# Expert rounds of a mixture-of-experts step: both passes side by side, gates applied to the outputs

### Which function is being tuned?

```python
def _moe(h, p):
    ...
    _, idx = lax.top_k(jnp.where(exp_mask, biased, MASK_NEG), TOP_K)
    w = jnp.take_along_axis(scores, idx, axis=1)
    w = w / jnp.sum(w, axis=-1, keepdims=True) * ROUTED_SCALE
    routed = _routed_experts(xt, idx, w, p["exp_w1"], p["exp_w3"], p["exp_w2"])
    shared = (jax.nn.silu(xt @ p["sh_w1"]) * (xt @ p["sh_w3"])) @ p["sh_w2"]
    return (routed + shared).reshape(bsz, L, D)

def _routed_experts(xt, idx, wts, w1, w3, w2):
    ...
        xb = x_pad[rows]
        return (jax.nn.silu(xb @ w1[e]) * (xb @ w3[e])) @ w2[e]
    ...
    return jax.ops.segment_sum(out * row_gate[:, None], row_token, num_segments=T + 1)[:T]
```

### What was edited?

Both gate/up stretches of a round now stand side by side, then the turns, transposes, scatter and gather, then the four fills of down. For that the outputs `y`, the hidden values and their transposes get a second buffer each (taken from a larger end of the arena), and the scatter of a round's outputs lies in the next round. The gate is no longer multiplied into the hidden values: ScalarE scales by it when it writes the high part of the outputs, and VectorE multiplies by it before it subtracts the high part. The turn of pass 0 moves to the head of its own round. The weight loads follow the new order. ScalarE and VectorE wait for the stores of the states before the first round.

```diff
-        ARENA = 22528
+        ARENA = 22976
...
+        sb("y_second", P, 2, D, dt=F32R),
+        sb("hid_second", P, FE),
+        sb("hidT_second", P, 2, P),
...
-    JOBS = [("H", 0, 0), ("HT", 0, 0), ("S", 1, 0), ("Y", 0, 0), ("Y", 0, 1), ("H", 1, 0), ("HT", 1, 0)] + GATHERS + \
-           [("S", 0, 0), ("Y", 1, 0), ("Y", 1, 1)]
-    JOBS_LAST = [("H", 0, 0), ("HT", 0, 0), ("Y", 0, 0), ("Y", 0, 1)]
-    JOBS_FIRST = AHEAD + [("H", 0, 0), ("X", 0, 1)] + JOBS[1:5] + \
-                 [("X", 0, 2), ("B", 0, 2), ("X", 0, 3), ("B", 0, 3), ("X", 0, 4)] + JOBS[5:]
+    DOWN = [("Y", a_, h) for a_ in range(2) for h in range(2)]
+    TURNED = [("S", 0, 0), ("HT", 0, 0), ("HT", 1, 0), ("S", 1, 0)]
+    JOBS = [("H", 0, 0), ("H", 1, 0)] + TURNED + GATHERS + DOWN
+    JOBS_LAST = [("H", 0, 0), ("S", 0, 0), ("HT", 0, 0), ("Y", 0, 0), ("Y", 0, 1)]
+    JOBS_FIRST = AHEAD + [("H", 0, 0), ("X", 0, 1), ("H", 1, 0), ("X", 0, 2), ("X", 0, 3), ("X", 0, 4)] + TURNED + \
+                 [("B", 0, 2), ("B", 0, 3)] + GATHERS + DOWN
...
+            pe.wait_ge(s_gq, q + 1)
+            close_bank(turn(0, open_bank(("S", 0, 0))))
+            if not first:
+                outputs_taken(0)
+                scatter(0, 0, 12)
+            turn_hidden(0)
+            if not first:
+                outputs_taken(1)
+                scatter(1, 0, 6)
+            if not last:
+                turn_hidden(1)
+                close_bank(turn(1, open_bank(("S", 1, 0))))
+            if first:
+                for i in (2, 3):
+                    close_bank(gate_row(i, open_bank(("B", 0, i))))
+            else:
+                scatter(1, 6, 12)
+            if not last:
+                pe.wait_ge(s_sel, q + 2)
+                for job in GATHERS:
+                    gather(job[2], open_bank(job))
+
+            for a_ in passes:
                 for h in range(2):
                     ps = open_bank(("Y", a_, h))
...
-                ins = on(y[:, HI, i * W:(i + 1) * W], ps, ACT.Copy)
+                act.wait_ge(s_gslot, 8 * q + 4 + 4 * a_)
+                ins = on(y[a_][:, HI, i * W:(i + 1) * W], ps, ACT.Copy, scale=gslot[:, a_:a_ + 1])
...
+        act.wait_ge(s_out.sem, 16 * 6)
         body(0, "first")
...
-                dve.wait_ge(s_gslot, 8 * q + 4 + 4 * a_)
-                ins = stt(hid[:, :], ps[:, FE:], gslot[:, a_:a_ + 1], sil[:, :], ALU.mult, ALU.mult)
+                ins = tt(hid[a_][:, :], ps[:, FE:], sil[:, :], ALU.mult)
...
-                ins = tt(y[:, LO, hh], ps, y[:, HI, hh].bitcast(F32), ALU.subtract)
+                dve.wait_ge(s_gslot, 8 * q + 4 + 4 * a_)
+                ins = stt(y[a_][:, LO, hh], ps, gslot[:, a_:a_ + 1], y[a_][:, HI, hh].bitcast(F32), ALU.mult, ALU.subtract)
...
+        def refill_round(at, q, kind="mid"):
+            second = experts_at(at(2 * q + 1))
+            refill_gate_up(1, second, q, kind)
+            refill_down(0, experts_at(at(2 * q)), q, kind)
+            refill_down(1, second, q, kind)
```

More of the change, by code:

```diff
@@ L2273, in experts @@
     HI, LO = 0, 1
-    w13, w2, xg, sel, selT, hid, sil, hidT, y, gslot, gate_parts, turn_by, expert_of, rowsE, farther = (
-        tiles[n] for n in ("w13", "w2", "xg", "sel", "selT", "hid", "sil", "hidT", "y", "gslot", "gate_parts", "turn_by", "expert_of",
+    w13, w2, xg, sel, selT, sil, gslot, gate_parts, turn_by, expert_of, rowsE, farther = (
+        tiles[n] for n in ("w13", "w2", "xg", "sel", "selT", "sil", "gslot", "gate_parts", "turn_by", "expert_of",
                            "rowsE", "farther"))
+    hid, hidT, y = ((tiles[n], tiles[n + "_second"]) for n in ("hid", "hidT", "y"))
     got, flags, where, qplaces, qgates, rounds, steps, plan = (
@@ L2301, in experts @@
     s_fin, s_step = sem("outputs_ready"), sem("last_step")
-    AHEAD = [("G0", 0, j) for j in range(4)] + [("B", 0, 0), ("B", 0, 1), ("X", 0, 0), ("S0", 0, 0)]
+    AHEAD = [("G0", 0, j) for j in range(4)] + [("B", 0, 0), ("B", 0, 1), ("X", 0, 0)]
     GATHERS = [("G", 0, j) for j in range(4)]
-    JOBS = [("H", 0, 0), ("HT", 0, 0), ("S", 1, 0), ("Y", 0, 0), ("Y", 0, 1), ("H", 1, 0), ("HT", 1, 0)] + GATHERS + \
-           [("S", 0, 0), ("Y", 1, 0), ("Y", 1, 1)]
-    JOBS_LAST = [("H", 0, 0), ("HT", 0, 0), ("Y", 0, 0), ("Y", 0, 1)]
-    JOBS_FIRST = AHEAD + [("H", 0, 0), ("X", 0, 1)] + JOBS[1:5] + \
-                 [("X", 0, 2), ("B", 0, 2), ("X", 0, 3), ("B", 0, 3), ("X", 0, 4)] + JOBS[5:]
+    DOWN = [("Y", a_, h) for a_ in range(2) for h in range(2)]
[4 more added lines that the diff above has]
+                 [("B", 0, 2), ("B", 0, 3)] + GATHERS + DOWN
     LISTS = {"first": JOBS_FIRST, "mid": JOBS, "last": JOBS_LAST}
@@ L2314, in readers @@
         kind, _, i = job
-        return {"H": ("act", "dve"), "HT": ("act",), "S": ("act",), "S0": ("act",), "Y": ("act", "dve"), "X": ("dve",), "B": ("act",),
+        return {"H": ("act", "dve"), "HT": ("act",), "S": ("act",), "Y": ("act", "dve"), "X": ("dve",), "B": ("act",),
                 "G": (("act",), ("dve",))[i % 2], "G0": (("act",), ("dve",))[i % 2]}[kind]
@@ L2335, in bank_of @@
     def bank_of(job, kind="mid"):
-        return psum[:, 6 + LISTS[kind].index(job) % 2, :]
+        odd = len(JOBS_FIRST) % 2 if kind == "first" else 0
+        return psum[:, 6 + (LISTS[kind].index(job) + odd) % 2, :]
     NPAIR = NX // 4
@@ L2359, in scatter @@
                 ins = mm(psum[:, t * 2 + h, :], lhsT=selT[:, a_, t * P:(t + 1) * P],
-                         rhs=y[:, part, h * W:(h + 1) * W], start=False, stop=False)
+                         rhs=y[a_][:, part, h * W:(h + 1) * W], start=False, stop=False)
             if hi == 12:
@@ L2433, in body @@
                 close_bank(plan_step(0, open_bank(("X", 0, 0))))
[L2434 to L2439, removed]
+            passes = range(1 if last else 2)
+            for a_ in passes:
+                ps = open_bank(("H", a_, 0))
                 if a_ == 0:
@@ L2449, in body @@
                 close_bank(ins)
[L2451 to L2456, removed]
-                    close_bank(plan_step(1, open_bank(("X", 0, 1))))
-                ps = open_bank(HT)
-                pe.wait_ge(s_read["dve"], read(q, "dve", H, kind))
+                if first and a_ == 0:
+                    close_bank(plan_step(1, open_bank(("X", 0, 1))))
@@ L2461, in body, with outputs_taken, turn_hidden @@
+            if first:
+                for i in (2, 3, 4):
+                    close_bank(plan_step(i, open_bank(("X", 0, i))))
+            def outputs_taken(a_):
+                for by in ("act", "dve"):
+                    pe.wait_ge(s_read[by], read(q - 1, by, ("Y", a_, 1)))
+            def turn_hidden(a_):
+                ps = open_bank(("HT", a_, 0))
+                pe.wait_ge(s_read["dve"], read(q, "dve", ("H", a_, 0), kind))
                 for f in range(2):
                     ins = nc.tensor.transpose(ps[:, f * P:(f + 1) * P],
-                                              hid[:, :].rearrange("s (p f) -> s f p", f=2)[:, f, :], ident[:, :])
+                                              hid[a_][:, :].rearrange("s (p f) -> s f p", f=2)[:, f, :], ident[:, :])
+                    if first and f == 0:
+                        ins.then_inc(s_scat, 1)
@@ L2479, in body @@
                     if h == 0:
-                        pe.wait_ge(s_read["act"], read(q, "act", HT, kind))
+                        pe.wait_ge(s_read["act"], read(q, "act", ("HT", a_, 0), kind))
                         for u in range(2):
@@ L2484, in body @@
                         for lo, hi, u in quarters:
-                            ins = mm(ps[lo:hi, :], lhsT=hidT[:, f, lo:hi], rhs=w2[:, a_, u, f, h * W:(h + 1) * W],
+                            ins = mm(ps[lo:hi, :], lhsT=hidT[a_][:, f, lo:hi], rhs=w2[:, a_, u, f, h * W:(h + 1) * W],
                                      start=f == 0, stop=f == 1)
                     close_bank(ins)
[L2488 to L2492, removed]
         HALVES = [(0, 64, 0), (64, 128, 1)]
@@ L2510, in tensor_part @@
                     ins = mm(psum[:, t * 2 + h, :], lhsT=selT[:, 0, t * P:(t + 1) * P],
-                             rhs=y[:, part, h * W:(h + 1) * W], start=False, stop=part == LO)
+                             rhs=y[0][:, part, h * W:(h + 1) * W], start=False, stop=part == LO)
                 ins.then_inc(s_summed, 1)
@@ L2522, in take @@
             if what == "H":
+                if a_:
+                    act.wait_ge(s_read["dve"], read(q, "dve", ("H", 0, 0), kind))
                 ins = on(sil[:, :], ps[:, 0:FE], ACT.Silu)
             elif what == "HT":
-                ins = on(hidT[:, :, :].rearrange("p f n -> p (f n)"), ps[:, 0:FE], ACT.Copy)
+                ins = on(hidT[a_][:, :, :].rearrange("p f n -> p (f n)"), ps[:, 0:FE], ACT.Copy)
             elif what in ("G", "G0"):
@@ L2530, in take @@
                 ins = on(g2row[:, cnd, h * W:(h + 1) * W], ps, ACT.Copy)
-            elif what in ("S", "S0"):
+            elif what == "S":
```

(39 more changed lines are left out.)

### What does the profiler show before the change?

The page is one execution under the profiler, slowest core; times in us unless marked ns, Lnnn a source line. Parts: engine busy times, 40 slices in busy tenths (PEclk is TensorE's granted clock), DMA queues, the critical chain, the costliest instruction groups (busy, mean ns, idle before and its releaser), DMA issues.

```text
span 1510.8 us, 19408 instructions
## 1 busy us (share of the span) xinstructions
PE 1463.2 (97%) x7424; PEld 929.2 (62%) x7424; DVE 460.2 (30%) x980; ACT 395.5 (26%) x898; POOL 86.4 (6%) x76
## 2 busy tenths in 40 slices
PE   6999999999989999999999999999999999999996
PEld 2555678776776666676875885545555555555553
DVE  3327231663233345422110264211111111221114
ACT  3212112122333234212320242222222222222223
POOL 0000010000012103221111000000000000000001
PEclk9999999999989999999999999999999999999998
DMA  8630423213111426712132425799999998999981
GB/s 317 201 99 28 126 84 111 84 56 111 57 56 56 126 90 253 257 36 77 56 98 84 152 112 237 309 420 389 374 373 379 369 362 360 365 377 377 375 339 42
DMA packets 104608, 308.64 MB, mean 204 GB/s; under 512 B 9711, under 2 KB 69864, under 8 KB 76136
## 3 DMA queue, kind: packets, MB, share of 16 engines
q1 hardware_dynamic: 97424, 303.59, 53.0%
q10 hardware_dynamic: 7128, 4.27, 1.0%
HBM read 304.70 MB, written 3.15 MB: 204 GB/s over the span
## 4 chain that ended last, share of the span: by engine, by line
PE 94%; DMA 2%; DVE 1%; issue 1%; ACT 1%; POOL 0%; ACTq 0%; POOLq 0%; DVEq 0%
PE banks L549 43%; PE banks L2447 15%; PE banks L2485 8%; PE banks L2359 6%; PE banks L2351 6%; PE banks L897 4%; PE banks L1039 1%; PE banks L754 1%; PE banks L556 1%; DMA ring<-in_ada_w 1%; PE banks L662 1%; PE banks L589 1%; DMA arena<-in_t_window 1%; PE banks L1087 1%; PE banks L2370 1%
## 5 line engine op out<-in xcount | busy, mean ns | idle before, releaser
L549 PE MATMUL banks<-hT,ring 128*128 128x384 f32 x1216 | 400.3, 488 | 2.3 <-ACT hT L1136 2.3
L549 PEld LDWEIGHTS banks<-hT,ring 128*128 128x128 f32 x1216 | 230.1, 191 | 158.1 <-ACT hT L1136 2.5
L2447 PE MATMUL banks<-w,xg 128*64 128x512 f32 (+1 forms) x1312 | 233.4, 593 | 1.6 <-issue 0.2
L2447 PEld LDWEIGHTS banks<-w,xg 128*64 128x64 f32 (+1 forms) x1312 | 81.7, 126 | 149.3 <-issue 137.8
L2485 PE MATMUL banks<-w,hidT 128*64 128x512 f32 (+1 forms) x656 | 120.7, 597 | 0.3 <-ACT hidT L2525 0.2
L2359 PE MATMUL banks<-y,selT 128*128 128x512 f32 x384 | 104.2, 406 | 0.0
L549 PE MATMUL banks<-yT,ring 128*128 128x384 f32 x256 | 90.0, 498 | 0.7 <-issue 0.7
L2359 PEld LDWEIGHTS banks<-y,selT 128*128 128x128 f32 x384 | 67.3, 188 | 37.6 <-issue 26.2
L2624 DVE TENSOR_TENSOR y<-banks,y 128x512 fp32r<-128x512 f32 x66 | 45.6, 692 | 132.9 <-ACT y L2541 132.9
L549 PE MATMUL banks<-ring,hT 128*128 128x256 f32 x384 | 85.7, 385 | 0.0
L549 PEld LDWEIGHTS banks<-ring,hT 128*128 128x128 f32 x384 | 74.1, 194 | 10.5
(11 more groups left out here) (400 smaller groups left out, 1469.7 us busy)
## 6 DMA issues: line engine op xcount, KB each, us to landing
w<-in_exp_w SPq DMA_DIRECT2D x198, 1024.0 KB, 8.8
ring<-in_w_in SPq DMA_DIRECT2D x46, 1024.0 KB, 5.4
ring<-in_ada_w SPq DMA_DIRECT2D x24, 1024.0 KB, 6.6
ring<-in_w_branch SPq DMA_DIRECT2D x8, 1024.0 KB, 6.7
ring<-in_w_out SPq DMA_DIRECT2D x4, 1024.0 KB, 6.5
arena<-in_sh_w SPq DMA_DIRECT2D x3, 1024.0 KB, 7.9
x<-in_x_sample SPq DMA_DIRECT2D x2, 512.0 KB, 12.1
out_y_sample<-x SPq DMA_DIRECT2D x2, 512.0 KB, 2.6
```

Source lines behind the costliest of these rows:

```text
L549: last = mm(out, lhsT=lhsT, rhs=rhs, start=i == 0, stop=i == len(pairs) - 1)
L2447: ins = mm(ps[lo:hi, :], lhsT=xg[:, k, a_ * P + lo:a_ * P + hi], rhs=w13[:, a_, u, :, k, :], start=k == 0, stop=k == KD - 1)
```

### How fast was the old version?

| | |
|---|---|
| time, median of 3 runs | 1508.08 us (1504.51 to 1511.63) |
| time of the profiled execution | 1512.58 us |
| its span in the profile | 1510.8 us |
| TensorE busy, over the span | 97% |
| chain that ended last, TensorE's share | 94% |
| gate/up of the experts, L2447, share of that chain | 15% |
| down, L2485 | 8% |
| scatter, L2359 | 6% |
| gather, L2351 | 6% |
| expert weights by DMA | 198 issues of 1,024 KB |

### What was expected?

The prediction took TensorE to bound the kernel; minus 3.7 us over 15 rounds plus 2.2 us in the first round gave about minus 1.5 us, hence 1506.5 us, range 1500 to 1512.

### Faster or slower?

The kernel needs nearly the same time, 0.33% more.

The kernel takes 1513.11 us after the change (median of 20 runs, 1507.84 to 1519.99) against 1508.17 us before (20 runs in the same session): the ratio is 1.0033, 95% interval 1.0018 to 1.0048. It is slower, by about 5 us.

The account below looks back on a forecast made before the run.

Parts of the forecast that it names:

- the half per cent called likeliest: Whole kernel: time within 0.5% of before, chance 0.73; faster by over 0.5% 0.17, slower by over 0.5% 0.10.
- That TensorE bounds the rounds: Expert rounds: TensorE busy 99.75 of 100 us at full clock, no wait between groups, so overlap as such wins nothing.
- only boundaries between kinds of work can be won: Later rounds: each change of work costs about 0.1 us, at most 0.2; eleven boundaries a round become nine.
- A gain of 0.1 to 0.4 us a round: Loop of 15 rounds: fewer boundaries, one way out of half-width work; 0.25 us a round, 3.7 us in all.
- A loss of 2.2 us in the first round: First round: TensorE waits for banks behind gate/up and the turns of the selection, about 2.2 us more than before.
- The one ahead of the second gate/up: First round: second pass's gate/up needs the bank just filled, whose readers end about 1.1 us after the last matmul.
- Those for the turns' readers: First round: transposes and turns follow without scatter between, so TensorE waits for banks behind a 2.0 us ScalarE reader.
- The way to slower that the prediction named: Down fills of the rounds: readers stall TensorE by 0.4 us a round, ending at 1513 us.
- The reason given for it: Down: four fills follow in two banks; one fill's readers (1.29 us) have little more time than the other's filling.

### Why was the prediction wrong?

The prediction was 1506.5 us, no change that counts, in a range of 1500 to 1512; measured were 1513.11 us against 1508.17 before. That is within the half per cent called likeliest, but outside the range, and slower where a little faster was forecast.

The main cause is the place of the gates. Scaling on ScalarE and multiplying on VectorE lengthened the chain of readers that empties a PSUM bank after a down fill, and that chain was already the pace-setter at this place, with under 0.1 us to spare: before, the next weight load followed the end of VectorE by 0.06 us, and its matmuls started on the dot. With the gates and the waits for them taken out of the changed kernel, a round takes 33.69 us instead of 34.09; 0.39 us times 15 rounds is 5.9 us, more than the whole loss. Put into the old order alone, they cost 0.48 us a round, and that kernel took 1513.66 us against 1507.57 in the same session (1.0036, 1.0015 to 1.0056). In the first down stretch of a round the chain grew by 0.32 us, in four links: 0.08 us for one more wait ahead of ScalarE, though it was long met, 0.09 us of ScalarE (0.60 to 0.69), 0.09 us for such a wait ahead of VectorE (it starts 0.12 instead of 0.03 us behind ScalarE), 0.06 us of VectorE (0.69 to 0.75). With 0.09 us to spare, the next matmuls came 0.22 us later. In the second down stretch the waits did not delay the readers, but the longer readers held TensorE back as well (3.90 us, 3.75 without the gates). Over a whole round, leaving out the gates gave 0.31 us back and leaving out the waits with them another 0.08. The Trainium skill, "ScalarE: Activation LUTs", under what a table load costs, gives about 93 ns for each operand that is read per partition instead of coming with the instruction; the trace agrees, with the 0.09 us of ScalarE.

Point by point:

- That TensorE bounds the rounds, 99.75 of 100 us busy, and that only boundaries between kinds of work can be won: TensorE does set the pace, but from the busy share it was taken that the other engines have slack. No wait showed because the readers ended just in time, not because there was room.
- A gain of 0.1 to 0.4 us a round, 0.25 likely, from fewer boundaries and one way out of half-width work: right in size. With the down readers of before, the new order took 0.27 us less a round, about 4 us in the loop. How it comes about was not forecast: as means of the 15 rounds gate/up takes 0.12 us less and the scatter 0.30, but the turns and the gather 0.19 more. The Trainium skill, "TensorEngine Tiling (Array Packing)", under key properties, says that changing the tiling mode drains TensorE; the trace agrees as far as it goes, by these 0.27 us for two boundaries fewer, though it cannot tell the drain from other costs of a boundary.
- A loss of 2.2 us in the first round, from waits for banks: too small, and in part for another reason. First round and end together lost 3.3 us, but the waits of TensorE in the first round grew only from 1.72 to 2.62 us. The one ahead of the second gate/up (0.69 us) came as forecast, but a wait of 0.83 us ahead of the transposes went away for it. Those for the turns' readers came as forecast too (0.93 and 0.18 us); one of 0.45 us was for the reader of a planning product. Not forecast was the granted clock, which stood at its lower level for some 6.8 us.
- The way to slower that the prediction named, that the readers of four fills in a row stall TensorE by 0.4 us a round and end at 1513 us: this is what happened, at 0.39 us and 1513.1 us. Here lies the step that failed: the longer readers were named as a tail and stood at nothing in the sum, where they measured 5.9 us. That both steps get longer was certain from the change, and the trace of before has the chain done 3.31 us after the start of the fill and the next matmuls at 3.46, so there was hardly room; by how much the steps and their waits would grow it did not show. The reason given for it was wrong as well: the two banks are as tight in the old order, where a round grew from 33.96 to 34.44 us.

The sum as the runs give it: minus 4.0 us (order, 15 rounds), plus 5.9 (longer readers), plus 3.3 (first round and end), which makes the 5.2 us of the two traces.

In the first round the room is small. With both turns of the selection moved ahead, that round was 3.85 us shorter at the full clock, but gate/up of pass 1 in the second round then waited 2.92 us for weights, and the kernel stayed at 1512.28 us. The side-by-side order needs the gate/up weights of both passes at the start of the second round, the old order those of one. In the changed kernel that matmul starts at about 977.8 us, 1.2 us after the weights landed in the other run, which issued their loads 0.6 us later (952.90 against 952.28 us). So hardly more than one to two us can be won there without earlier loads; this bound is worked out from the two traces, not tried.

How much of the 3.3 us is the clock is shown in part. In the traced run 0.9 us are waits, and the two gate rows behind them took 1.7 us more at the lower clock (3.73 us for sixteen matmuls, 2.03 for sixteen at the full clock). The three traced kernels with this first round all show the fall, for 3.4, 6.8 and 10.2 us, so it differs from run to run. The mean clock of the changed kernel was 0.9899 against 0.9916, which is worth 2.6 us, but other stages of the program have falls too, and how many of these 2.6 us belong to the first round stays open.

### What carries over to other kernels?

When PSUM banks are filled and emptied in turn, add up the chain of one bank (fill, hand-over, each reader, release) and compare it with the start of the next work that needs the bank: a bottleneck engine at 99% busy says nothing on how near that chain is. Moving a cheap multiply onto such a chain can cost more than a reordering wins, and a wait that comes with it lengthens the chain too; the same multiply on the hidden values before, done 0.48 us ahead of the transposes that read them (1026.42 and 1026.90 us), held nothing up. Before shortening a first round, look at what the next round needs from DMA and when those loads can be issued.

### What was not expected of the hardware?

Waits that had long been met, one ahead of the ScalarE reader and one ahead of the VectorE reader, moved their starts: ScalarE by 0.08 us (2.07 against 1.99 us after the start of the fill) and VectorE by another 0.09 (0.12 against 0.03 us behind ScalarE). But they did so only in the first down stretch of a round: in the second, with the same two waits, ScalarE started at 1.99 us and VectorE 0.03 us behind it. Why is open.

TensorE's granted clock fell to 1.2 GHz among the small matmuls of the changed first round, and not always behind a wait. In the changed kernel it fell at 950.6 us, in the wait of 0.45 us and ahead of the one of 0.93; with the gates left out at 941.0 us, in a turn behind the planning products, with no wait ahead of it since gate/up; with the waits left out as well at 944.9 us, behind waits of 0.45 and 1.12 us through which it had stayed at 1.00. It fell again behind a single wait of 2.92 us (0.57 in the four microseconds from 977 us). Before the change, waits of 0.83, 0.23 and 0.20 us among like work left it at 1.00, and with the turns moved ahead it stayed there too, behind the same planning products. What decides it stays open.
